# A four-layer streaming trunk: second folding in layer 2, weight copies ahead of u, output weights and x behind the last convolution, later joins, stores in quarters

### Which function is being tuned?

```python
h = x
for i in range(4):
    hn = rmsnorm(h, norm_g[i])
    y = conv_branch(hn) if i % 2 == 0 else pool_branch(hn)
    h = h + y
return rmsnorm(h, final_g)

def conv_branch(h):                       # 1024 channels, 31 taps
    a, b, z = split(h @ w_in, 3)
    u = a * sigmoid(b)
    u = depthwise_causal_conv(u, dw) + dw_b
    u = layernorm(u, ln_g, ln_b)
    return (silu(u) * silu(z)) @ w_out

def pool_branch(h):                       # 4 groups, windows 2, 4, 8, 16
    u, z = split(h @ w_in, 2)
    for each group: d = causal_mean(u, window) - u;  y_g = d @ w_grp[g]
    y = (concat(y_g) + b_grp) * scale
    return (y * silu(z)) @ w_out
```

### Which lines change?

The foldings of the second pooling layer, with their ten loads and eight write-outs, go from layer 0 (e = 6 and 7) to layer 2 (e = 3 and 4); the load of their scale is split in two. In the first tile SyncE issues the copies of the a and b weights of block e ahead of the shuffle of u of that block (of blocks 0 and 1 ahead of everything else in the layer), and the copies of z behind all reads of v. In every convolution layer the loads of the output weights wait for the last convolution, and the reload of x of its first chunk goes ahead of them. At the end of a tile, the sums and joins of the last norm of chunk 0 come some blocks later, and the join of chunk 1 goes to the start of the next tile. The last stores go out in quarters, not halves.

```diff
+FOLD_AT = {(3, 0): (0, 1), (3, 1): (2,), (3, 2): (3,), (4, 0): (4, 5), (4, 1): (6,), (4, 2): (7,)}
+def folds(g, e, c):
+    return [(g // 2, k) for k in FOLD_AT.get((e, c), ())] if g in (0, 2) else []
...
-                if g == 0 and e in (2, 6):
-                    f = e // 4
+                if g in (0, 2) and e == 2:
                     for i in range(10):
-                        _piece((g, "F", f, i), ("w", w_fold(f, i)), ("fold", f, 7, 1))
+                        _piece((g, "F", j, i), ("w", w_fold(j, i)), ("fold", j, 7, 1))
...                                           # TensorE, start of tile t, L == 0
+                                if (c, e) == (0, 0):
+                                    join(t - 1, 4, 1)
                                 if (c, e) == (0, 1):
                                     strips(t - 1, 4, 2)
...                                           # TensorE, output projection of layer 3
-                            if (c, e) == (2, 1):
+                            if (c, e) == (2, 2):
                                 strips(t, 4, 0)
-                            if (c, e) == (2, 3):
+                            if (c, e) == (2, 5):
                                 join(t, 4, 0)
-                            if (c, e) == (2, 5):
+                            if (c, e) == (2, 7):
                                 strips(t, 4, 1)
-                            if (c, e) == (2, 7):
-                                join(t, 4, 1)
...                                           # ScalarE, start of tile t
-                        for e in range(NQ):
-                            square_x(t - 1, 4, 2, e)
+                        high(t - 1, 4, 1)
...
+                                if (c, e) == (0, 0):
+                                    root(t - 1, 4, 1)
+                                    for k in range(NQ):
+                                        square_x(t - 1, 4, 2, k)
...                                           # GpSimd, layer 0
-                        for i in range(10):
-                            load(0, "F", 1, i)
...                                           # GpSimd, other convolution layers
+                        if g == 2:
+                            for i in range(10):
+                                load(g, "F", 1, i)
+                            load_ab(g, 3)
                         load_ab(g, 4)
-                        load_ab(g, 5)
-                        later = [("A", e, p) for e in range(6, NQ) for p in (1, 0)]
+                        if g > 2:
+                            load_ab(g, 5)
+                        later = [("A", e, p) for e in range(5 if g == 2 else 6, NQ) for p in (1, 0)]
                         later += [("Z", e) for e in range(NQ)]
                         for e in range(2, NQ):
-                            for key in later[0:2]:
+                            few = 3 if g == 2 and e > 5 else 2
+                            for key in later[0:few]:
                                 load(g, *key)
...
                             build(n, e)
-                    for e in range(4):
-                        load(g, "O", e)
+                    q.wait_ge(m_conv, 8 * n + 8)
                     if L == 0 and t:
                         reload_x(t, 0, 0)
                         reload_x(t, 0, 1)
-                    for e in range(4, NQ):
+                    for e in range(NQ):
                         load(g, "O", e)
...                                           # GpSimd, pooling layer
-                        for e in range(4):
+                        for e in range(3 if g == 1 else 4):
                             load_ab(g + 1, e)
...                                           # SyncE, convolution layer
+                    if t == 0:
+                        for e in range(2):
+                            keep(g, "A", e, 1)
+                            keep(g, "A", e, 0)
                     shuffle_u(g, 0)
                     shuffle_u(g, 1)
...
+                        if t == 0:
+                            keep(g, "A", e, 1)
+                            keep(g, "A", e, 0)
                         shuffle_u(g, e)
-                        if t == 0:
-                            for ee in ((0, 1, 2) if e == 2 else (e,)):
-                                keep(g, "A", ee, 1)
-                                keep(g, "A", ee, 0)
                         if e > 2:
                             read_v(g, e - 2)
                     for e in range(6, 8):
                         write_v(g, e)
-                        if t == 0:
-                            for ee in range(4 * e - 24, 4 * e - 20):
-                                keep(g, "Z", ee)
                         read_v(g, e)
                     if t == 0:
-                        for e in range(NQ):
-                            keep(g, "O", e)
+                        for kind in "ZO":
+                            for e in range(NQ):
+                                keep(g, kind, e)
...                                           # SyncE, the last stores
-                h = 4 * N[c]
-                q.wait_ge(v_nrm, norms_done(NT - 1, 4, c, 4 * i + 3))
+                h = 2 * N[c]
+                q.wait_ge(v_nrm, norms_done(NT - 1, 4, c, 2 * i + 1))
```

More of the change, by code:

```diff
@@ L151, in _make_ring @@
                     _ring(WIDE if (e, c) == (2, 0) else SMALL, "a", g, e, c)
[L152 to L155, removed]
+                    for j, k in folds(g, e, c):
+                        for h in range(2):
+                            _ring(SMALL, "fold", j, k, h)
         else:
@@ L310, in build_program @@
         uT = vreg[:].rearrange("r (b c) -> r b c", b=NB)
-        scr = vreg[:, 5 * TT:5 * TT + 4096].bitcast(F32)
+        scr = vreg[:, 5 * TT:5 * TT + 2048].bitcast(F32)
         stage = slot[3][:].rearrange("r k n -> r (k n)").rearrange("r (i h c) -> r i h c", i=4, h=2)
@@ L339, in build_program @@
         d_o = [[sem(f"d_o{c}_{i}") for i in range(2)] for c in range(3)]
-        d_ol = [[sem(f"d_ol{c}_{i}") for i in range(2)] for c in range(3)]
+        d_ol = [[sem(f"d_ol{c}_{i}") for i in range(4)] for c in range(3)]
         d_uph = [sem(f"d_uph{i}") for i in range(2)]
@@ L505, in fold @@
                     for i in range(10):
-                        weights(0, "F", j, i)
+                        weights(2 * j, "F", j, i)
                 for h in range(2):
@@ L511, in fold @@
                             mm = q.matmul(out=o[:, (gi % 2) * 256:(gi % 2) * 256 + 256],
-                                          lhsT=wr[:, wslot(0, "F", j, 2 * gi + kk), k * 128:k * 128 + 128],
-                                          rhs=wr[:, wslot(0, "F", j, 8 + gi // 2),
+                                          lhsT=wr[:, wslot(2 * j, "F", j, 2 * gi + kk), k * 128:k * 128 + 128],
+                                          rhs=wr[:, wslot(2 * j, "F", j, 8 + gi // 2),
                                                  (gi % 2) * 512 + kk * 256:(gi % 2) * 512 + kk * 256 + 256],
@@ L637, in tensor_program @@
                             proj_ab(g, e, c)
-                            if g == 0:
-                                for fj, fk in FOLD_AT.get((e, c), ()):
-                                    fold(fj, fk)
+                            for fj, fk in folds(g, e, c):
+                                fold(fj, fk)
                             if (e, c) in STAT_AB:
@@ L754, in silu_z @@
                 lo = lo_out(t, L, c)
-                if g == 0 and c == 0 and e == 0:
+                if g in (0, 2) and c == 0 and e == 0:
                     for i in range(4):
-                        q.wait_ge(d_st[i], 64)
+                        q.wait_ge(d_st[i], 32 * (g // 2 + 1))
                 q.wait_ge(m_p, PLACE[("z", g, c, e)] + 1)
@@ L891, in scalar_program @@
                         tanh_b(g, e, 0)
-                        if g == 0:
-                            for fj, fk in FOLD_AT.get((e, 0), ()):
-                                fold_out(fj, fk)
+                        for fj, fk in folds(g, e, 0):
+                            fold_out(fj, fk)
                         if e == 3:
@@ L899, in scalar_program @@
                         tanh_b(g, e, 1)
-                        if g == 0:
-                            for fj, fk in FOLD_AT.get((e, 1), ()):
-                                fold_out(fj, fk)
+                        for fj, fk in folds(g, e, 1):
+                            fold_out(fj, fk)
                         if nxt:
@@ L910, in scalar_program @@
                         shuffle_u(g, e)
-                        if g == 0:
-                            for fj, fk in FOLD_AT.get((e, 2), ()):
-                                fold_out(fj, fk)
+                        for fj, fk in folds(g, e, 2):
+                            fold_out(fj, fk)
                     ys = [(c, e) for c in range(3) for e in range(NQ)]
@@ L975, in scalar_program @@
                             square_x(t, 4, c, e)
```

(59 more changed lines are left out.)

### Where does the old version spend its time?

How to read it: one execution, slowest core, us unless ns; L and a number is a source line. 1 busy time by engine, 2 the same in 40 slices (tenths; PEclk the granted TensorE clock), 3 DMA queues, 4 the chain that set the end, 5 groups by cost and what they waited for, 6 DMA issues and landing times.

```text
span 1984.3 us, 38239 instructions; the slowest of 8 cores (1961.4 to 1984.3 us)
## 1 busy us (share of the span) xinstructions
PE 1815.6 (92%) x13522; PEld 919.1 (46%) x13693; DVE 886.0 (45%) x1398; ACT 818.8 (41%) x1396; POOL 569.8 (29%) x510
## 2 busy tenths in 40 slices
PE   3595799998989989999999999998999999999996
PEld 1253344554444545544554544454544454544453
DVE  2243272452363365265254365256337235327335
ACT  4121363342365353364343266434246334236433
POOL 4132252004353103552112542210535200425100
PEclk9798999999999999999999999999999999999998
DMA  9589935438965325841123542122872112541202
GB/s 215 113 158 186 194 85 108 91 50 170 191 195 107 92 95 156 244 166 43 49 73 81 158 141 83 48 93 67 235 256 83 46 49 50 145 130 49 60 27 117
DMA packets 196233, 233.09 MB, mean 117 GB/s; under 512 B 131696, under 2 KB 142064, under 8 KB 192080
## 3 DMA queue, kind: packets, MB, share of 16 engines
q0 software_dynamic: 39888, 116.56, 24.3%
q1 hardware_dynamic: 124160, 101.32, 19.3%
q10 hardware_dynamic: 32000, 12.74, 3.1%
HBM read 179.90 MB, written 63.08 MB: 122 GB/s over the span
## 4 chain that ended last, share of the span: by engine, by line
PE 71%; DMA 12%; DVE 8%; issue 4%; ACT 2%; SPq 2%; ACTq 1%; another core or an unknown queue 0%; POOL 0%; DVEq 0%; POOLq 0%
PE ps L434 20%; PE ps L601 17%; PE ps L525 16%; PE ps L543 10%; DMA vt<-phases 8%; PE ps L456 3%; DVE slot L999 3%; PE ps L579 2%; DVE x L1108 1%; DVE x L999 1%; PE ps L414 1%; DMA vreg<-vt 1%; DMA wbf<-wr 1%; DMA phases<-phases 1%; DVE tmp L1083 1%
## 5 line engine op out<-in xcount | busy, mean ns | idle before, releaser
L434 PE MATMUL ps<-slot,wr 128*128 128x512 bf16 (+3 forms) x2242 | 472.5, 364 | 37.6 <-DMA wr<-w 15.8
L525 PE MATMUL ps<-slot,wr 128*128 128x512 bf16 (+4 forms) x2252 | 478.7, 361 | 25.1 <-ACT slot L764 19.9
L434 PEld LDWEIGHTS ps<-slot,wr 128*128 128x128 bf16 x2304 | 220.8, 99 | 262.9 <-issue 54.2
L1250 POOL TENSOR_TENSOR cw<-band,prm_sb 128x2560 bf16<-128x2560 f32 x48 | 226.2, 4717 | 404.8 <-PE ps L456 178.7
L525 PEld LDWEIGHTS ps<-slot,wr 128*128 128x128 bf16 x2304 | 217.9, 99 | 215.6 <-issue 33.4
L764 ACT ACTIVATE slot<-ps 128x512 bf16<-128x512 f32 (+4 forms) x288 | 157.1, 551 | 282.1 <-PE ps L525 251.3
L1108 DVE TENSOR_TENSOR x<-x,ps 128x512 f32<-128x512 f32 (+1 forms) x288 | 176.5, 625 | 155.8 <-PE ps L601 155.3
L543 PE MATMUL ps<-wr,slot 128*128 128x512 bf16 (+1 forms) x1032 | 235.4, 379 | 6.6 <-DVE slot L999 5.7
L1013 DVE SCALAR_TENSOR_TENSOR phases<-tmp,ps 128x512 bf16<-128x512 f32 (+2 forms) x144 | 91.2, 636 | 332.4 <-PE ps L434 198.2
L601 PE MATMUL ps<-slot,wr 128*128 128x512 bf16 (+2 forms) x1136 | 231.1, 362 | 7.7 <-DVE hl L989 6.8
L601 PE MATMUL ps<-vreg,wr 128*128 128x512 bf16 (+3 forms) x1152 | 229.3, 357 | 9.2 <-DVE x L1108 5.3
(11 more groups left out here) (70 smaller groups left out, 1235.2 us busy)
## 6 DMA issues: line engine op xcount, KB each, us to landing
wr<-wbf POOLq DMA_DIRECT2D x192, 256.0 KB, 3.7
wr<-w POOLq DMA_DIRECT2D x116, 256.0 KB, 9.2
wbf<-wr SPq DMA_DIRECT2D x96, 256.0 KB, 7.2
wr<-wps POOLq DMA_DIRECT2D x48, 256.0 KB, 4.0
vt<-phases SPq DMA_DIRECT2D x32, 352.0 KB, 3.7
vreg<-vt SPq DMA_DIRECT2D x32, 352.0 KB, 5.1
x<-x POOLq DMA_DIRECT2D x8, 1024.0 KB, 15.0
band<-band SPq DMA_DIRECT2D x48, 160.0 KB, 5.6
```

What stands on the lines that cost most here:

```text
L434: mm = q.matmul(out=o[:, lo:N[c]], lhsT=wr[:, w, k * 128:k * 128 + 128], rhs=hn(g, c)[:, k, lo:], start=(k == 0), stop=(k == NQ - 1))
L525: mm = q.matmul(out=o[:, lo:N[c]], lhsT=wr[:, w, k * 128:k * 128 + 128], rhs=hn(g, c)[:, k, lo:], start=(k == 0), stop=(k == NQ - 1))
L1250: q.tensor_tensor(out=cw[w][:].rearrange("r g (c i) -> r g c i", i=P), in0=band[w][:].rearrange("r (g i) -> r g i", i=P).unsqueeze(2) .to_ ...
```

### What were the times without the change?

| What | Value |
|---|---|
| Median of 3 runs | 1981.99 us (1973.02 to 2008.38) |
| The profiled execution's own time | 1985.83 us |
| Its span on the slowest core | 1984.3 us |
| TensorE matmuls busy | 1815.6 us (92%) |
| VectorE, ScalarE, GpSimd busy | 886.0, 818.8, 569.8 us |
| Mean DMA rate | 117 GB/s |
| Granted TensorE clock, mean of the slowest core | 0.973 |
| TensorE busy in the first four of 40 slices, in tenths | 3, 5, 7, 9 |

### Did it help?

Faster: a run takes 0.68% less time than it did.

The kernel after takes 1970.78 us (median of 20 runs, 1956.49 to 2176.26); 20 runs of the kernel before have a median of 1993.01 us (1973.02 to 2284.80). The ratio of the kernel after to the kernel before is 0.9932, with a 95% interval of 0.9907 to 0.9958, so about 13.5 us (0.0068 x 1982) are gained where 34 were forecast. The medians of the 20 runs hold some disturbed executions, which the ratio leaves out. The profiled execution took 1971.25 us, with a span of 1969.7 us on its slowest core.

The account below looks back on a forecast made before the run. TensorE, busy 92% of the span, sets the time, with loads setting the end in layer 0 of the first tile. Terms: -48 + 8 + 7 + 3 - 4 - 1 = -35 us, giving 1948 us, range 1928 to 1970 us.

Parts of the forecast that it names:

- The wait for the weights of e = 3: Layer 0, first tile: early copies remove TensorE's 15.8 us wait and some 2.5 us of slow matmuls, 18 us in all.
- The second folding: Leaves layer 0: 12.6 us wait, about 1 us slow clock, 8.3 us matmuls; layer 2 gets 8.3 us matmuls, 7 us waits.
- Less traffic behind the folding: Layer 0: less traffic should halve the later waits (5.6 us and two similar ones), saving 8 us.
- late output weights: Output weights starting only behind the last convolution have less time to land: 3 us lost in layer 0.
- The joins: At the two tile ends the joins cost waits of 4.1 and 4.5 us; moving them should save 4 us.
- The way to the other side: Layer 2's e=6 load delays a band build, late output weights stall both layers: 40 us come back, ending near 1987 us.
- The end: Last stores of the kernel: quarter stores should save 1 us.

### Why was the prediction wrong?

The forecast was 1948 us, 34 us less; the change brought about 13.5 us. The main cause of what was gained is the order of two transfers: with the copies of the a and b weights issued ahead of the shuffles of u as the only change, the kernel took 1955.08 us, ratio 0.9893 (0.9862 to 0.9924), no less of a gain than the whole change brings (0.9932, 0.9907 to 0.9958). The main cause of what is missing is two parts that cost time in the second and third tile: with the joins and the loads of output weights and x put back to their old places and all else kept, it took 1949.75 us, ratio 0.9873, about 12 us better than the change as made. A stage below runs from the first matmul of one projection (a/b, z or output) of a layer to the first of the next; its length is the median of the eight cores in one profiled execution.

- **The wait for the weights of e = 3 (right).** Forecast: 18 us, since the load waits for a copy that stands behind three shuffles of u. In the kernel before, GpSimd stood until 86.2 us for that copy before it could issue the load; in the kernel after it issued the load at 63.6 us. With the copies alone the a/b stage of layer 0 fell from 159.5 to 143.8 us, 15.7 us. The forecast missed that layer 2 holds the same order: there the copies alone took another 5.9 us off a/b.
- **The second folding (mechanism right, cost in layer 2 too small).** Forecast: 22 us out of layer 0, and 8.3 us of matmuls plus 7 us of waits back in layer 2. Beside the early copies the folding took 22.5 us out of layer 0's a/b stage (143.8 to 121.3) and put 18.7 us into layer 2's (85.9 to 104.6), by two runs that also differ in the later copies of z and the stores in quarters; on the slowest core of the kernel after, waits of 3.7 us for u and 3.3 us for a band matrix stand in that stage. Moved by itself it gave nothing (ratio 1.0019): TensorE then stood 16.43 us in layer 2 for the weights of e = 3, as it had stood in layer 0. The two parts were summed as independent; the second needs the first. Against the kernel before, a/b and z of layer 2 grew by 13.2 us, near the 15 us forecast, which is luck: the copies, which the forecast did not count there, paid for part of it.
- **Less traffic behind the folding (8 us, wrong).** Layer 0's z stage fell only from 60.0 to 57.2 us; a new wait of 8.5 us for u stood at its start. With a 3 us debit for the late output weights the forecast for the layer was 45 us, and 40.7 us came. This stage differs by 2 us between kernels whose code up to there is the same. The later copies of the z weights, which fall into it, were never run alone: it took 59.0 us with only the early copies, 56.2 us with only the folding moved and 53.0 us with the whole change but for the joins and the late loads. So what each part did in this stage stays open.
- **The joins (wrong in sign).** Forecast: 4 us saved, since the waits for them were 4.1 and 4.5 us. The waits are links of one chain through ScalarE, VectorE and TensorE; to put the join later moved the chain into the first blocks of the next tile. The output stages before the tile ends fell by 2.0 and 2.4 us, the a/b stages behind them grew by 6.0 and 5.1 us, 6.7 us net. With the joins put back alone all four stages had their old lengths, and the kernel took 1951.93 us, ratio 0.9892.
- **The reload of x (not in the sum).** The forecast priced late output weights for the first tile only. In the later tiles the six loads of x go out with the eight of output weights as one burst, and the change placed that burst on the write of the last block of v: 24.1 us until it landed and a wait of 8.7 us of TensorE on the slowest core in the second tile, 8.8 us over the two z stages (99.7 to 108.5). Two runs settle it: with the loads early again the stages were 51.0 and 51.3 us, 6.2 of the 8.8 us back, and the block before the last met the burst (23.7 us), as in the kernel before (22.4 us); with the burst held back still longer, behind the last read of v, they were 45.9 and 45.9 us. So lateness was not the harm, the collision was; the kernel before, at 49.9 and 49.8 us, had one too. Why 2.6 of the 8.8 us remained with the loads early again stays open. In the convolution layers of those tiles that load no x, the same wait before the output weights cost nothing (46.0 to 45.9 us and 46.7 to 45.9 us). The Trainium skill, "DMA: Bandwidth & Descriptors", Issuing engines are not separate DMA queues, says that transfers issued by different engines run on the same 16 DMA engines and interleave; the trace agrees, as a 352 KB write issued by SyncE took 24.1 us beside GpSimd's burst and 3.1 us to its read without it.
- **The way to the other side (its mechanism came, not its price).** The forecast named a load for block e = 6 in layer 2 that stands ahead of a band build in GpSimd's queue and waits for the folding, and 40 us with it. In the kernel after GpSimd stood 27.9 us at that load, and TensorE then waited 3.3 us for the band matrix, on every core alike.
- **The end (right).** Forecast: 1 us from stores in quarters. The last output stage fell from 57.4 to 56.6 us.

The sum: 45 - 40.7 = 4 us less gained in layer 0, 10.7 us from the joins (a gain of 4 us forecast, a loss of 6.7 us measured) and 8.8 us from the z stages with the burst, less 2 us in layer 2, make up 22 of the 23 us between the forecast sum (-35) and the measured stages (-12.1). Of the change as made, then, the early copies and the folding they allow carry nearly all of the gain, and the joins and the burst took back about 13 us (6.7 and 6.2).

### What carries over to other kernels?

Where a load overwrites a buffer that is also being copied out, look at what stands ahead of the copy in its issuing queue: here moving the copies ahead of transfers that wait for compute was worth about 21 us. Do not price a wait by its length when it is a link of a serial chain: putting the link later moves the wait to where the next work starts. Before holding back a burst, look for the small transfer on the path to the end that it will now meet; holding it until that transfer has landed can be better than either time.

### What did the runs show of the hardware?

- A 352 KB write that otherwise landed in 3 to 4.4 us took 22 to 24 us when it was issued into a burst of 7,680 KB (six x loads, eight of 256 KB) from another engine's queue.
- Behind waits of 3.1 and 3.0 us TensorE's next 16 matmuls took 4.81 and 5.32 us instead of 3.62, with a granted clock of 0.75 and 0.68 instead of 1.00, so each of these short waits cost 1.2 to 1.7 us more than its length.
